# Between output and up projection: the last tile's turn, the pieces of the combined activations and two differences in another place

## What was changed

The turn of the last tile's rows is issued ahead of the fourth instead of the fifth early product. For f = 0 the combined products begin with 7 instead of 6. The combined activations are cut in other pieces: 6 in two halves, 7 in three tiles and one, and 5, 4 and 3 whole. ScalarE and VectorE take pieces, weights and copies in another order. The last tile's two differences (t24) go from GpSimd to VectorE, and GpSimd makes the weight combination 7 first. VectorE takes the sums of the first two combined products ahead of the low parts of combination 3.

```diff
@@ -1156,7 +1156,7 @@
         UP_ORDER = list(BEFORE)
         SPLIT_ORDER = list(BEFORE)
         def up_turns(f):
-            return (6, 7, 5, 4, 3) if f < NPRE else (1, 6, 7, 5, 2, 4, 3)
+            return (7, 6, 5, 4, 3) if f == 0 else (6, 7, 5, 4, 3) if f < NPRE else (1, 6, 7, 5, 2, 4, 3)
 
         for f in range(FP):
             SPLIT_ORDER += [(f, i) for i in up_turns(f)]
@@ -1186,7 +1186,7 @@
                     if (g, j) == (f, i):
                         return SPLIT_ORDER[count:max(count, target)]
 
-        S_ORDER = (5, 6, 7, 3)
+        S_ORDER = (7, 5, 6, 3)
 
         def s_count(f, i):
             return 4 * f + S_ORDER.index(i) + 1
@@ -1207,9 +1207,8 @@
         def c_bank(f, which):
             return banks(4 * (f % 2) + "abcd".index(which))
 
-        BT_ORDER = [(i, part) for part in range(2) for i in (6, 7, 5, 4, 3)]
-        BT = numbered(BT_ORDER)
-        BT_COLS = (slice(0, 3 * P), slice(3 * P, 4 * P))
+        BT_PIECES = {(6, 0): (0, 2), (7, 0): (0, 3), (7, 1): (3, 4), (6, 1): (2, 4), (5, 1): (0, 4), (4, 1): (0, 4), (3, 1): (0, 4)}
+        BT = numbered(list(BT_PIECES))
 
         def up_weights(f, i):
             first = (f, i) in BEFORE
@@ -2023,8 +2022,8 @@
                 nc.scalar.activation(ring_hi[r][:, :, :], up_weights(f, i), ACT.Copy).then_inc(u_hi_ready, 1)
 
             def bt_hi_part(i, part):
-                cols = BT_COLS[part]
-                tiles = HT - 1 + part
+                begin, tiles = BT_PIECES[(i, part)]
+                cols = slice(begin * P, tiles * P)
                 if i in (6, 4):
                     act.wait_ge(t24_ready, 2 * tiles)
                 elif i == 5:
@@ -2035,6 +2034,8 @@
                     act.wait_ge(h2_raw_ready, HT + tiles)
                 if i != 6:
                     act.wait_ge(out_done, NT)
+                elif part == 0:
+                    act.wait_ge(m_turned, NT)
                 nc.scalar.activation(bt_hi[i][:, :, cols], bt_raw[i][:, :, cols], ACT.Copy).then_inc(bt_hi_ready, 1)
 
             def first_bank(f):
@@ -2070,6 +2071,7 @@
                     h2_out(t - 1)
                 x_new_square(t)
             up_hi(0, 1)
+            bt_hi_part(6, 0)
             out_square(NT - 1)
             up_hi(1, 1)
             h2_out(NT - 2)
@@ -2077,25 +2079,24 @@
             p1_out(0)
             x_new_square(NT - 1)
             up_hi(1, 2)
-            bt_hi_part(6, 0)
+            up_hi(2, 1)
+            bt_hi_part(7, 0)
             p1_out(1)
-            bt_hi_part(7, 0)
-            bt_hi_part(5, 0)
+            h2_out(NT - 1)
+            up_hi(2, 2)
+            bt_hi_part(7, 1)
+            up_hi(0, 7)
             c11_out(0)
-            up_hi(2, 1)
-            up_hi(2, 2)
-            bt_hi_part(4, 0)
-            h2_out(NT - 1)
-            bt_hi_part(3, 0)
+            bt_hi_part(6, 1)
+            up_hi(0, 6)
+            p1_out(2)
             c11_out(1)
-            p1_out(2)
-            for i in (6, 7, 5, 4, 3):
-                bt_hi_part(i, 1)
-            up_hi(0, 6)
-            up_hi(0, 7)
+            bt_hi_part(5, 1)
+            up_hi(0, 5)
+            bt_hi_part(4, 1)
+            up_hi(0, 4)
             c11_out(2)
-            up_hi(0, 5)
-            up_hi(0, 4)
+            bt_hi_part(3, 1)
             up_hi(0, 3)
             for f in range(FP):
                 for i in up_turns(f):
@@ -2638,7 +2639,8 @@
                 nc.vector.tensor_tensor(ring_lo[r][:, :, :], up_weights(f, i), ring_hi[r][:, :, :].bitcast(F32), ALU.subtract).then_inc(u_lo_ready, 1)
 
             def bt_lo_part(i, part):
-                cols = BT_COLS[part]
+                begin, end = BT_PIECES[(i, part)]
+                cols = slice(begin * P, end * P)
                 dve.wait_ge(bt_hi_ready, BT[(i, part)])
                 nc.vector.tensor_tensor(bt_lo[i][:, :, cols], bt_raw[i][:, :, cols], bt_hi[i][:, :, cols].bitcast(F32), ALU.subtract).then_inc(bt_lo_ready, 1)
 
@@ -2656,29 +2658,41 @@
                 x_new_add(t)
                 out_mean(t, 1)
                 h2_norm(t)
+            def t24_last():
+                cols = slice((HT - 1) * P, HT * P)
+                dve.wait_ge(t24_ready, 2 * (HT - 1))
+                dve.wait_ge(t1_ready, HT)
+                dve.wait_ge(h2_raw_ready, NT)
+                nc.vector.tensor_tensor(h_raw[:, 0:HK, cols], h_b22[:, :, cols], h_t1[:, :, cols], ALU.subtract).then_inc(t24_ready, 1)
+                dve.wait_ge(t24_ready, 2 * HT - 1)
+                nc.vector.tensor_tensor(h_raw[:, HK:KT, cols], h_raw[:, HK:KT, cols], h_raw[:, 0:HK, cols], ALU.subtract).then_inc(t24_ready, 1)
+
             up_lo(0, 1)
+            bt_lo_part(6, 0)
             t1_part(NT - 2)
             out_mean(NT - 1, 0)
             up_lo(1, 1)
             out_norm(NT - 1)
             x_new_add(NT - 1)
+            up_lo(0, 2)
             t3_part(NT - 2)
-            up_lo(0, 2)
             out_mean(NT - 1, 1)
+            h2_norm(NT - 1)
             up_lo(1, 2)
-            h2_norm(NT - 1)
-            bt_lo_part(6, 0)
-            bt_lo_part(7, 0)
             up_lo(2, 1)
-            up_lo(2, 2)
-            bt_lo_part(5, 0)
             t1_part(NT - 1)
             t3_part(NT - 1)
-            bt_lo_part(4, 0)
-            bt_lo_part(3, 0)
-            for i in (6, 7, 5, 4, 3):
-                bt_lo_part(i, 1)
-                up_lo(0, i)
+            bt_lo_part(7, 0)
+            up_lo(2, 2)
+            bt_lo_part(7, 1)
+            up_lo(0, 7)
+            t24_last()
+            bt_lo_part(6, 1)
+            up_lo(0, 6)
+            bt_lo_part(5, 1)
+            up_lo(0, 5)
+            bt_lo_part(4, 1)
+            up_lo(0, 4)
 
             def psum_add(f, what, bank, other, dst):
                 nc.vector.tensor_tensor(dst, c_bank(f, bank), other, ALU.add).then_inc(c_step, 1)
@@ -2700,6 +2714,8 @@
                     if f >= 2:
                         dve.wait_ge(act_sums, 4 * (f - 2) + 4)
                         dve.wait_ge(act_stored[f % 2], 112 * (f // 2))
+                    elif f == 0:
+                        dve.wait_ge(bt_lo_ready, BT[(3, 1)])
                     dve.wait_ge(c_step, c_count(f, "u3"))
                     psum_add(f, "c22", "d", u3_buf[:, :], c22[f % 2][:, :])
                     relu_square(f, "c22r", c22[f % 2])
@@ -2717,11 +2733,15 @@
                 dve.wait_ge(d_hi_ready, 2 * n + 2)
                 nc.vector.tensor_tensor(db_lo[s][:, :], d_moving(n), db_hi[s][:, :].bitcast(F32), ALU.subtract).then_inc(d_lo_ready, 1)
 
+            c_out(0, 6)
+            c_out(0, 7)
+            bt_lo_part(3, 1)
+            up_lo(0, 3)
             for f in range(FP):
                 for i in up_turns(f):
                     if (f, i) == (FP - 1, 3):
                         d_lo(0)
-                    if i > 2:
+                    if i > 2 and (f, i) not in ((0, 6), (0, 7)):
                         c_out(f, i)
                     for g, j in splits_after(f, i):
                         up_lo(g, j)
@@ -2947,11 +2967,14 @@
                 pool.wait_ge(o_mean, n + 1)
                 nc.gpsimd.tensor_tensor(o_rs[:, col:col + 1], o_ms[:, col:col + 1], halves[:, 0:1], ALU.pow).then_inc(o_power, 1)
 
-            def t24_part(t):
+            def t2_part(t):
                 cols = slice((t - HT) * P, (t - HT + 1) * P)
                 pool.wait_ge(t1_ready, t - HT + 1)
                 pool.wait_ge(h2_raw_ready, t + 1)
                 nc.gpsimd.tensor_tensor(h_raw[:, 0:HK, cols], h_b22[:, :, cols], h_t1[:, :, cols], ALU.subtract).then_inc(t24_ready, 1)
+
+            def t4_part(t):
+                cols = slice((t - HT) * P, (t - HT + 1) * P)
                 pool.wait_ge(t24_ready, 2 * (t - HT) + 1)
                 nc.gpsimd.tensor_tensor(h_raw[:, HK:KT, cols], h_raw[:, HK:KT, cols], h_raw[:, 0:HK, cols], ALU.subtract).then_inc(t24_ready, 1)
 
@@ -2961,18 +2984,18 @@
                 dst = s_w[:, S_ORDER.index(i), :, :]
                 if f >= 1:
                     pool.wait_ge(u_lo_ready, SPLIT[(f - 1, i)])
-                if i == 5:
+                if i == 7:
                     pool.wait_ge(top_loaded[f % 2], 16 * (NPAIR // 2 + top_count(f)))
                     pool.wait_ge(bot_loaded[f % 2], 16 * (NPAIR // 2 + f // 2 + 1))
+                    nc.gpsimd.tensor_tensor(dst, a11, a21, ALU.subtract).then_inc(s_ready, 1)
+                elif i == 5:
                     nc.gpsimd.tensor_tensor(dst, a21, a22, ALU.add).then_inc(s_ready, 1)
                 elif i == 6:
                     pool.wait_ge(s_ready, s_count(f, 5))
-                    nc.gpsimd.tensor_tensor(dst, s_w[:, 0, :, :], a11, ALU.subtract).then_inc(s_ready, 1)
-                elif i == 7:
-                    nc.gpsimd.tensor_tensor(dst, a11, a21, ALU.subtract).then_inc(s_ready, 1)
+                    nc.gpsimd.tensor_tensor(dst, s_w[:, S_ORDER.index(5), :, :], a11, ALU.subtract).then_inc(s_ready, 1)
                 else:
```

(19 more changed lines are left out.)

## The computation

```python
x = x + rms_norm(concat(fox_o, gdn_o) @ w_out, post_mix_norm)
h = rms_norm(x, pre_mlp_norm)
y = square(relu(h @ w_up)) @ w_down        # 1024 x 1024, 1024 x 4096, 4096 x 1024
x = x + rms_norm(y, post_mlp_norm)
```

## Where the time went without the edit

| | us |
|---|---|
| median of three runs | 1391.35 |
| lowest and highest | 1386.46, 1392.39 |
| the profiled execution | 1389.17, its span 1386.7 |
| TensorE matmul busy | 1319.8 (95%) |
| VectorE busy | 918.7 (66%) |
| ScalarE busy | 645.6 (47%) |
| GpSimd busy | 540.9 (39%) |
| TensorE busy, 790 to 1066 us | 276.00 of 276.00 |

### One profiled run, no edit

One profiled execution on the slowest core, in us unless ns is written; L12 is line 12 of the kernel. 1 busy time (PEld: TensorE's weight loads), 2 busy tenths in 40 slices (PEclk: granted clock), 3 DMA queues, 4 the chain that ended last, 5 costly groups with the idle time before them and its releaser, 6 DMA issues.

```text
span 1386.7 us, 19443 instructions
## 1 busy us (share of the span) xinstructions
PE 1319.8 (95%) x6800; PEld 1111.0 (80%) x6800; DVE 918.7 (66%) x1506; ACT 645.6 (47%) x1381; POOL 540.9 (39%) x438
## 2 busy tenths in 40 slices
PE   5999999998899999998999899999999999999996
PEld 4778888887798989887887688888887888888885
DVE  6977776657678786753557996555555674444567
ACT  6655333446657576663335332333322444445453
POOL 3742333214423332334013776656563354441001
PEclk9999999999899999998999999999999999999999
DMA  6233223346514142043222455434535983334433
GB/s 198 62 123 121 78 85 112 122 152 204 162 33 123 46 119 57 9 107 92 82 85 77 122 188 167 149 125 143 167 137 192 374 283 99 99 94 159 157 93 150
DMA packets 145319, 178.58 MB, mean 129 GB/s; under 512 B 19852, under 2 KB 92860, under 8 KB 145224
## 3 DMA queue, kind: packets, MB, share of 16 engines
q1 hardware_dynamic: 145224, 177.35, 40.0%
HBM read 124.31 MB, written 53.00 MB: 128 GB/s over the span
## 4 chain that ended last, share of the span: by engine, by line
PE 78%; DVE 11%; DMA 3%; issue 3%; ACT 3%; POOL 1%; SPq 1%; DVEq 0%; ACTq 0%; POOLq 0%
PE ps L3425 7%; PE ps L3427 7%; PE ps L3426 7%; PE ps L3438 6%; PE ps L3439 6%; PE ps L3440 6%; PE ps L3082 6%; PE ps L3084 6%; PE ps L3083 6%; PE ps L3131 5%; PE ps L3266 3%; PE ps L3377 2%; PE ps L3379 2%; PE ps L3378 2%; PE ps L3252 2%
## 5 line engine op out<-in xcount | busy, mean ns | idle before, releaser
L3438 PE MATMUL ps<-db_hi,da_hi 128*128 128x512 f32 x448 | 175.3, 391 | 4.0 <-DVE db_lo L2718 4.0
L3439 PE MATMUL ps<-db_lo,da_hi 128*128 128x512 f32 x448 | 174.4, 389 | 0.0
L3440 PE MATMUL ps<-db_hi,da_lo 128*128 128x512 f32 x448 | 174.3, 389 | 0.0
L2716 DVE TENSOR_TENSOR da_lo<-a_raw,da_hi 128x512 fp32r<-128x512 f32 x112 | 85.6, 764 | 121.0 <-ACT da_hi L2124 120.9
L2124 ACT ACTIVATE da_hi<-a_raw 128x512 fp32r<-128x512 f32 x112 | 70.7, 631 | 159.1 <-PE ps L3440 138.1
L3425 PE MATMUL ps<-bt_hi,ring_hi 128*128 128x512 f32 x320 | 127.2, 397 | 5.1 <-DVE ring_lo L2638 5.1
L3427 PE MATMUL ps<-bt_hi,ring_lo 128*128 128x512 f32 x320 | 126.1, 394 | 0.0
L3426 PE MATMUL ps<-bt_lo,ring_hi 128*128 128x512 f32 x320 | 125.7, 393 | 0.0
L3082 PE MATMUL ps<-i_bt_hi,i_ring_hi 128*128 128x512 f32 x280 | 111.0, 396 | 3.0 <-DVE i_ring_lo L2216 1.6
L3084 PE MATMUL ps<-i_bt_hi,i_ring_lo 128*128 128x512 f32 x280 | 110.3, 394 | 0.0
L3083 PE MATMUL ps<-i_bt_lo,i_ring_hi 128*128 128x512 f32 x280 | 110.0, 393 | 0.0
(11 more groups left out here) (382 smaller groups left out, 3447.7 us busy)
## 6 DMA issues: line engine op xcount, KB each, us to landing
a_raw<-act_dram SPq DMA_DIRECT2D x112, 256.0 KB, 2.6
act_dram<-s_act SPq DMA_DIRECT2D x64, 256.0 KB, 2.2
wd<-in_w_down_dram SPq DMA_DIRECT2D x15, 1024.0 KB, 7.7
act_dram<-c SPq DMA_DIRECT2D x48, 256.0 KB, 4.8
w_top<-in_w_up_dram SPq DMA_DIRECT2D x18, 512.0 KB, 4.2
w_bot<-in_w_up_dram SPq DMA_DIRECT2D x16, 512.0 KB, 5.4
i_top<-in_w_in_dram SPq DMA_DIRECT2D x14, 512.0 KB, 3.9
i_bot<-in_w_in_dram SPq DMA_DIRECT2D x14, 512.0 KB, 5.2
```

Source lines behind the costliest of these rows:

```text
L2716: nc.vector.tensor_tensor(da_lo[s][:, :], a_raw[n % 4][:, :], da_hi[s][:, :].bitcast(F32), ALU.subtract).then_inc(d_lo_ready, 1)
L3438: nc.tensor.matmul(acc, da_hi[s][:, cols], db_hi[s][:, :], start=start, stop=False, skip_group_check=True)
L3439: nc.tensor.matmul(acc, da_hi[s][:, cols], db_lo[s][:, :], start=False, stop=False, skip_group_check=True)
L3440: return nc.tensor.matmul(acc, da_lo[s][:, cols], db_hi[s][:, :], start=False, stop=stop, skip_group_check=True)
```

## Measured

New time over old: 1.0040, so close to no change.

The changed kernel takes 1394.91 us, the median of 20 runs (1392.58 to 1397.87), and the kernel before 1390.94 us, the median of 20 runs beside it. The medians differ by 3.97 us, 0.3%. The estimated ratio is 1.0040, with a 95% interval of 1.0031 to 1.0049, which is some 5.6 us. Either way the change makes the kernel slower. The profiled execution took 1397.87 us, the longest of the 20, its span 1395.9 us.

What follows compares the result with a forecast made beforehand. TensorE was taken as held up by engines preparing the last tile's operands, with VectorE, sharing with GpSimd, setting the order. Removed waits less an about 6 us gap and 1 us returned gave 1389 us, range 1382 to 1394.

Steps and rivals of the forecast that it cites:

- TensorE waits for what the other engines prepare, and about 12 us can be won at most.: Between output and up projection: TensorE idles 1.40, 1.93, 5.14 and 0.78 us, plus about 2.9 us of clock; about 12 us recoverable.
- The 1.40 us wait goes, and the last tile's norm comes 1 us sooner.: Early products: weights no longer stand behind the residual sum and another difference, removing 1.40 us; norm about 1 us sooner.
- The last early product, (2,2), starts near 768 us, held by a copy that stands on ScalarE behind combination 6.: Its releasing copy waits for VectorE's two new differences; start near 768 instead of 764.5 us, after a gap of about 6 us.
- the path that the prediction named: ScalarE's copy releasing the last early product stands behind combination 6's last piece, which waits for VectorE's two differences; gap about 6 us.
- TensorE is then 2 to 3 us ahead of before.: At the combined products: the first follows without a wait, and TensorE reaches full rate some 2 to 3 us ahead of before.
- The low part of combination 3 stands, on VectorE, ahead of the sum that product (0,3) waits for; that returns about 1 us.: Combined products: combination 3's low part now precedes the sum its own product waits for, giving back about 1 us of gain.
- The strongest way to slower: That sum also waits behind two weight differences beside GpSimd; late wait grows to 4 us, then 1395 us; slower by over 0.5%: 0.05.
- That VectorE and GpSimd hold each other up: They share something, so their times are added: some 14 us of work together from 752 us to combination 6's last piece.

## Looking back

### Why the change made the kernel slower, and where the prediction missed

In what follows (f, i) is product i of column-tile pair f, and starts are counted from the turn of tile 6, which both kernels reach alike.

The main cause of the loss is that combined activations 5, 4 and 3 are now made whole, behind the last tile and the early products. Before, three quarters of each were made ahead of the first combined product. With only these three cut again in three tiles and one, and the first parts made early, the kernel took 1389.90 us, ratio to before 1.0002 (0.9991 to 1.0013) instead of 1.0040 (1.0031 to 1.0049). TensorE's wait ahead of combined product (0,3) fell from 3.38 to 0.23 us, though its largest wait, 7.83 us ahead of an early product, stayed at 7.40 us. Of the 6.45 us by which the changed kernel is late at the down projection, 5.97 came back. Cutting the pieces and making them earlier were not tried apart, and the last tile's two differences were not put back on GpSimd alone.

A second, smaller cost is a late load. With only the low part of weights (1,2) made ahead of the last tile's norm again, so that the load of weights (2,1) is issued sooner, 3.6 us came back (1390.85 us, ratio 1.0007, 0.9995 to 1.0018), while the 3.38 us wait stayed. The two edits together brought 5.73 us, so their gains do not add.

The prediction was 1389 us, in a range of 1382 to 1394; 1394.91 us were measured. Its points:

- *TensorE waits for what the other engines prepare, and about 12 us can be won at most.* Held as a reading of the kernel before: 9.25 us of waits and one fall of the clock. From 790 us to the down projection what was lost was carried, too: 5.7 us behind at product (1,6), 6.45 us at the down projection.
- *The 1.40 us wait goes, and the last tile's norm comes 1 us sooner.* The wait went, and the residual sum took 1.23 us instead of 2.28 us. But the norm then started beside GpSimd and took 2.31 us, where it had taken 1.28 us, so TensorE waited 0.72 us for the turn behind it.
- *The last early product, (2,2), starts near 768 us, held by a copy that stands on ScalarE behind combination 6.* Missed: 774.24 us, or 771.6 us with the 2.61 us taken off by which this profile was late already. The gap stood elsewhere. That copy waited only for its own product. The prediction passed over the copy that releases product (1,2): ScalarE now meets the weights (2,1) first, and stands 8.98 us for their load. The load is issued when VectorE has split weights (1,2), which now comes behind the norm and beside GpSimd. With only the copy for (1,2) put first the kernel took 1391.57 us, and the path that the prediction named became the gate: 5.83 us ahead of (2,2).
- *TensorE is then 2 to 3 us ahead of before.* Missed: 0.6 us ahead at the second combined product. The old 9.25 us of waits had become 9.33 us, with one fall of the clock in each kernel up to there.
- *The low part of combination 3 stands, on VectorE, ahead of the sum that product (0,3) waits for; that returns about 1 us.* This is the step that turned the sign. The place was right, the size was not: 6.3 us were lost from the second combined product to product (1,6). The wait was 3.38 us, 0.99 us stood ahead of the product before it, and behind it seven matmuls started 0.43 us apart instead of 0.23 us, about 1.4 us more. The prediction saw the low part in VectorE's order, but had no term for what it is made from: three whole pieces in a row on two engines, about 17.7 us from the first piece on ScalarE (775.15 us) to TensorE's product (792.86 us). With only the sum put ahead of the weights' low parts, 1394.03 us were measured: product (1,6) started 2.6 us earlier, of which 1.3 us were left at the down projection.
- *The strongest way to slower* named a late wait of 4 us at this product, and 1395 us, which lies outside the stated range. Place and time came nearly so, the cause only in part: it put the wait down to two weight differences beside GpSimd, and with the sum taken ahead of the weights' low parts the wait was still 1.97 us. That 1395 us fits so well is in part luck.

That VectorE and GpSimd hold each other up was rightly counted. The Trainium skill, "GPSIMD Engine Reference", section "Key points", says that GpSimd shares its SBUF interfaces with VectorE and contends with VectorE instructions that have two SBUF inputs. The trace agrees: the norm with two such inputs took 2.31 us beside GpSimd, against 1.28 us in the kernel before, and the other norm, with one input in PSUM, took 1.28 us beside a GpSimd difference of 1.29 us.

What stays open: whether the early wait and the late chain can both be cut. With the early pieces and the early split of weights (1,2) together 1389.72 us were measured, ratio 0.9992 (0.9978 to 1.0006), and the stretch from the turn of tile 6 to the down projection was no shorter than with the early pieces alone (323.92 and 323.68 us). There VectorE took the pieces ahead of the last tile's two differences, and TensorE waited 2.64 us for a copy that stands behind them on ScalarE.

### What to carry to other kernels

Work that fills an engine's idle time during a wait is not free to be moved behind it: ask what the engine will have to do there, one piece after another, and count it to the consumer. In an engine with one queue, an instruction that waits for a load holds up every later one; follow each load back to what frees its buffer before its consumer is moved forward (here 8.98 us on ScalarE, 7.83 us on TensorE). A wait that goes can return at another product, so compare starts counted from a common instruction and not the longest wait.

### What was not expected of the hardware

- VectorE and GpSimd took turns by whole instructions where both read SBUF. In the changed kernel instructions of GpSimd, VectorE, GpSimd, VectorE and GpSimd in turn ended at 755.67, 756.76, 757.89, 758.43 and 759.55 us, each 0.5 to 1.1 us behind the end of the other engine's. GpSimd's difference of 512 elements (1.26 us alone) took 2.26 us beside the norm, and a low part of 512 elements on VectorE (0.69 us alone) took 1.76 us.
- The granted clock fell behind waits of 2.99, 3.38, 3.46 and 7.83 us, and behind one of 2.64 us in a kernel where it had just come back from a fall; behind 2.68 us in another kernel it did not. In each fall seven to ten matmuls started about 0.43 us apart instead of 0.23 us.
- The turn of tile 6, ahead of all that was changed, began anywhere from 741.0 to 746.8 us in these profiles. In the two earliest, 741.0 and 741.4 us, the mean granted clock from 600 to 740 us was 0.99, in the other six 0.96. Single profiles of this kernel can't be compared by their spans to better than some 5 us.
